# Weights of 32 experts in whole matrices of 4 MB instead of halves of 2 MB, and a last block shared by three engines

## The chip, the core and the metric

The kernel runs on one core of a Trainium2 chip. The core has TensorE (PE in the profile: matrix products into PSUM), VectorE (DVE), ScalarE (ACT), GpSimd (POOL), SyncE (SP, which here only issues DMAs), and 16 DMA engines between the chip's main memory and SBUF, its on-chip memory. The metric is the device time of one execution in microseconds. Shown times are medians of three runs. The profile comes from one more execution.

## The reference

One decoder block over 256 tokens of width 2048, all in float32:

```
h = RMSNorm(x);  q, k, v, u = h @ W_in
a = windowed attention(q, k, v);  s = diagonal SSM + GELU + half-GLU(u)
x = x + concat(RMSNorm(a), RMSNorm(s)) @ W_out
t = RMSNorm(x)
for each of 32 experts e (4 groups of 8; each token goes to 2 experts of 1 group):
    hid = silu(t @ w_gate[e]) * (t @ w_up[e]) * weight[token, e]     # w_gate, w_up: 2048 x 512
    x  += hid @ w_down[e]                                            # w_down: 512 x 2048
out = RMSNorm(x)
```

The weights of the experts are 32 x 3 matrices of 4 MB (4.19 million bytes), 402.7 MB in all, and every one is read once.

## The kernel before, in words

The mixer part (projection, attention, SSM, output projection) takes the first 400 us or so. Then the routing is worked out on the chip: each token's two experts are found, the tokens are sorted by expert, and a matmul with a selection matrix gathers them into `h_sorted` (line 1509). From there on the experts are worked through in order, each on a window of 64 sorted rows. Where an expert has more than 64 rows, a loop of extra blocks follows behind the 32; in this data that loop runs no times.

One block of an expert has four parts on TensorE:

- gate and up (lines 1546 and 1547): 16 chunks of the depth, each a matmul of the 64 rows with 512 columns of w_gate (into the upper half of bank 0) and one with w_up (into the lower half). The two run side by side. A float32 matmul stands as two rows in the profile.
- turn (line 1560): four transposes of the hidden values. They wait for ScalarE's silu (line 733) and VectorE's product of gate and up (`gate`, line 1191), and ScalarE copies the result to SBUF (line 737).
- combine (lines 1581 and 1582): the output rows of the block before are put back to their tokens by a matmul with a 0/1 matrix, four column blocks for each of two token blocks b. The values are split into a high and a low part (`y_hi` on ScalarE, line 740; `y_lo` on VectorE, line 1206). VectorE adds each result to the residual `x1` (`add_rows`, line 1198). Four PSUM banks are used, so the combine of token block 1 waits for the adds of token block 0 (semaphore `summed`).
- down (line 1569): the hidden values times w_down, 16 matmuls.

TensorE's order within a block is gate and up, combine b = 0, turn, combine b = 1, down. VectorE's order is gate, eight adds, the 0/1 matrix of this block (lines 1201 and 1203), the two `y_lo`. GpSimd copies the next window of 64 rows (`hs`, line 486) when gate and up are over.

SBUF holds a ring of six slots of 2 MB. Each expert matrix is fetched as two halves: GATE_A, UP_A, GATE_B, UP_B, DOWN_A, DOWN_B, each a DMA of 128 partitions with one run of 16 KB. SP issues a piece when TensorE has counted the slot free on `ring_consumed` (`refill`, line 381). TensorE waits for each piece's semaphore where it is first used. For expert 1 two pieces go to an extra pair of slots (`side`).

The end of the kernel is the combine of the last block, the sums of squares (line 762), the root (line 764), the final scale by 1/rms and g_final on VectorE (line 1234), and four stores of 512 KB (line 423).

## Time and profile before

| | |
|---|---|
| median of three runs | 1379.66 us (1375.43 to 1381.63) |
| the profiled execution | 1378.85 us, span 1377.0 us |
| TensorE busy | 1237.3 us, 90% of the span |
| VectorE, ScalarE, GpSimd busy | 481.6, 264.2, 70.1 us |
| chain that ended last | DMA 45%, PE 44%, DVE 4%, ACT 3% |
| read from main memory | 451 MB |

The span goes from the first instruction to the last; the execution's own time is 1.85 us more. The page cuts the span into 40 slices of 34.4 us and gives for each what the DMA engines moved. A DMA share of 1.0 means that all 16 engines have a packet in hand all the time. PEclk is the granted clock of TensorE: 1.0 is 2.4 GHz, 0.5 is 1.2 GHz. In the timeline an end of a matmul is modelled, so starts are the safer numbers.

### The profile page before, as it was taken

The numbers are of one execution on the slowest core, as the hardware profiler recorded it, in microseconds if no ns is written. First come the engines' busy times: TensorE is split into PE (matmuls) and PEld (weight loads), VectorE is DVE, ScalarE is ACT, GpSimd is POOL, SyncE is SP. The second block draws the span as 40 slices with busy tenths as digits, with TensorE's granted clock in tenths as the row PEclk, the third lists the DMA queues.
The fourth block names the chain that finished last, engine by engine and source line by source line (L and its number), as shares of the span: only waits on it lengthen the run. The fifth ranks groups of instructions, "written<-read, shape, count | busy, mean of one in ns | idle before, by whom it ended". The sixth has DMA issues, their size and how long they took to land.

```text
span 1377.0 us, 15476 instructions
## 1 busy us (share of the span) xinstructions
PE 1237.3 (90%) x5850; PEld 655.0 (48%) x5850; DVE 481.6 (35%) x831; ACT 264.2 (19%) x483; POOL 70.1 (5%) x77
## 2 busy tenths in 40 slices
PE   6898989799999999989988998989898989899886
PEld 6787977588876333333333333333333333333332
DVE  6574633545643222232222332222232222332225
ACT  4517343443423000000000000000000000000002
POOL 3202000000000000000000000000000000000000
PEclk9887999899999999999999999999999999999997
DMA  6411462165375899999999999999999999999992
GB/s 227 134 61 62 91 142 74 61 244 202 142 329 242 361 429 428 428 427 429 429 428 428 429 429 428 429 428 429 427 429 429 428 427 429 429 428 428 428 430 109
DMA packets 62953, 454.26 MB, mean 330 GB/s; under 512 B 5547, under 2 KB 26316, under 8 KB 37708
## 3 DMA queue, kind: packets, MB, share of 16 engines
q1 hardware_dynamic: 61772, 452.88, 80.5%
q10 hardware_dynamic: 1152, 0.98, 0.2%
q8 instruction: 20, 0.33, 0.1%
q14 instruction: 9, 0.07, 0.0%
HBM read 451.35 MB, written 2.49 MB: 330 GB/s over the span
## 4 chain that ended last, share of the span: by engine, by line
DMA 45%; PE 44%; DVE 4%; ACT 3%; issue 2%; SPq 1%; DVEq 0%; ACTq 0%
DMA ring_mem<-in_w_up 42%; PE psum L1546 18%; PE psum L1274 6%; PE psum L1569 2%; PE psum L1439 2%; PE psum L1441 2%; PE psum L1440 2%; PE psum L1314 2%; PE psum L1421 2%; PE psum L1547 1%; DMA arena<-bias_skew 1%; DMA ring_mem<-in_w_in 1%; PE psum L1509 1%; SPq L381 1%; ACT ring_mem L604 1%
## 5 line engine op out<-in xcount | busy, mean ns | idle before, releaser
L1546 PE MATMUL psum<-ring_mem,arena 128*64 128x512 f32 x1008 | 462.2, 613 | 62.0 <-DMA ring_mem<-in_w_up 62.0
L1547 PE MATMUL psum<-ring_mem,arena 128*64 128x512 f32 x1008 | 463.3, 615 | 0.0
L1546 PEld LDWEIGHTS psum<-ring_mem,arena 128*64 128x64 f32 x1008 | 138.8, 141 | 357.3 <-issue 357.2
L1569 PE MATMUL psum<-ring_mem,arena 128*64 128x512 f32 x1024 | 239.4, 622 | 0.5 <-issue 0.5
L1191 DVE SCALAR_TENSOR_TENSOR arena<-psum,arena 64x512 f32<-64x512 f32 x32 | 24.2, 757 | 484.7 <-ACT arena L733 484.5
L1198 DVE TENSOR_TENSOR arena<-psum,arena 128x512 f32<-128x512 f32 x256 | 156.0, 682 | 1.9 <-PE psum L1582 0.9
L1569 PEld LDWEIGHTS psum<-ring_mem,arena 128*64 128x64 f32 x1024 | 73.7, 143 | 150.4 <-issue 150.4
L1547 PEld LDWEIGHTS psum<-ring_mem,arena 128*64 128x64 f32 x1008 | 138.8, 141 | 0.0
L1274 PE MATMUL psum<-arena,ring_mem 128*128 128x256 f32 x512 | 116.4, 389 | 2.3 <-DMA ring_mem<-in_w_in 2.3
L733 ACT ACTIVATE arena<-psum,arena 64x512 f32<-64x512 f32 x32 | 21.9, 685 | 484.7 <-PE psum L1547 484.7
L1274 PEld LDWEIGHTS psum<-arena,ring_mem 128*128 128x128 f32 x512 | 99.8, 196 | 16.9 <-DMA ring_mem<-in_w_in 2.5
L1206 DVE TENSOR_TENSOR y_lo<-psum,y_hi 128x512 fp32r<-128x512 f32 x64 | 41.2, 686 | 186.2 <-ACT y_hi L740 186.2
L1581 PE MATMUL psum<-y_hi,place_part 64*128 64x512 f32 x256 | 93.2, 475 | 2.4 <-DVE y_lo L1206 2.1
L740 ACT CAST y_hi<-psum 128x512 fp32r<-128x512 f32 x64 | 34.4, 589 | 304.5 <-PE psum L1569 304.5
L486 POOL COPY arena<-arena 128x1024 f32 x31 | 32.7, 1056 | 884.3 <-PE psum L1547 835.5
L1582 PE MATMUL psum<-y_lo,place_part 64*128 64x512 f32 x256 | 77.2, 398 | 0.0
L1581 PEld LDWEIGHTS psum<-y_hi,place_part 64*128 64x128 f32 x256 | 36.1, 185 | 63.8 <-DVE arena L1198 34.1
L1439 PE MATMUL psum<-w_parts,parts 128*128 128x512 f32 x128 | 50.5, 395 | 0.5 <-DVE w_parts L1021 0.5
L1441 PE MATMUL psum<-w_parts,parts 128*128 128x512 f32 x128 | 49.9, 390 | 0.0
L1440 PE MATMUL psum<-w_parts,parts 128*128 128x512 f32 x128 | 49.8, 389 | 0.0
L1560 PE MATMUL psum<-ident,arena 128*128 128x128 f32 x128 | 24.3, 313 | 23.7 <-DVE arena L1191 23.7
L1021 DVE TENSOR_TENSOR w_parts<-ring_mem,w_parts 128x2048 fp32r<-128x2048 f32 x16 | 36.0, 2295 | 15.0 <-ACT w_parts L676 15.0
(320 smaller groups left out, 1021.5 us busy)
## 6 DMA issues: line engine op xcount, KB each, us to landing
ring_mem<-in_w_down SPq DMA_DIRECT2D x64, 2048.0 KB, 18.1
ring_mem<-in_w_gate SPq DMA_DIRECT2D x63, 2048.0 KB, 16.1
ring_mem<-in_w_up SPq DMA_DIRECT2D x63, 2048.0 KB, 20.5
ring_mem<-in_w_in SPq DMA_DIRECT2D x9, 2048.0 KB, 9.5
ring_mem<-in_w_out SPq DMA_DIRECT2D x8, 2048.0 KB, 7.9
arena<-in_x SPq DMA_DIRECT2D x4, 1024.0 KB, 6.1
ring_mem<-in_w_glu SPq DMA_DIRECT2D x2, 2048.0 KB, 7.7
arena<-bias_skew SPq DMA_DIRECT2D x8, 256.0 KB, 14.4
```

The costliest lines, as they stand in the source:

```text
L1021: TT(w_lo[k % 2][:, half, :], slot3(n % PRE, 8)[:, half, :], w_hi[k % 2][:, half, :], ALU.subtract).then_inc(w_lo_ready, 1)
L1198: TT(xs, psum[:, 4 + n, :], xs, ALU.add).then_inc(summed, 1)
L1206: TT(y_lo[:, h, :], psum[:, 2 + h, :], y_hi[:, h, :], ALU.subtract).then_inc(y_lo_ready, 1)
L1274: last = mm(psum[:, proj_bank(n), T * m:T * m + T], w[:, k, P * m:P * m + P], hT[:, k, :], start=(k == 0), stop=(k == DC - 1))
L1439: mm(o, mix_hi[:, c0 + c, t], hi[:, c, :], start=(c == 0), stop=False)
L1440: mm(o, mix_hi[:, c0 + c, t], lo[:, c, :], start=False, stop=False)
L1441: last = mm(o, mix_lo[:, c0 + c, t], hi[:, c, :], start=False, stop=(c == 7))
L1546: g = mm(psum[0:64, 0, :], rows[:, 8 * half + c, :], wg[:, c, :], start=st, stop=sp_)
L1547: u = mm(psum[64:128, 0, :], rows[:, 8 * half + c, :], wu[:, c, :], start=st, stop=sp_)
L1569: last = mm(psum[64 * (n % 2):64 * (n % 2) + 64, 2 + n // 2, :], hid[:, 2 * half + c, :], w[:, c, 512 * n:512 * n + 512], start=(half == 0 ...
L1581: mm(psum[:, 4 + n, :], place[ps, P * b:P * b + P], y_hi[ps, n // 2, :], start=True, stop=False)
L1582: mm(psum[:, 4 + n, :], place[ps, P * b:P * b + P], y_lo[ps, n // 2, :], start=False, stop=True).then_inc(comb_mm, 1)
```

## The change

- Each expert matrix is one DMA of 4 MB, 128 partitions with one run of 32 KB. Four slots of 4 MB (`wide`) take the place of the ring of six and of `side`. The slots are used in turn, (3e + t) mod 4 for matrix t of expert e, so that TensorE's loop body now holds four experts, three stand ahead of the loop and four behind it.
- SP issues GATE of expert e when down of e - 2 is over (`rows_mm`), and UP and DOWN of e when gate and up of e - 1 are over (`gu_done`).
- TensorE waits for the whole GATE and the whole UP ahead of an expert's first matmul. Combine b = 0 stands behind chunk 12 of gate and up; three of the four combines of b = 1 stand ahead of turn, the fourth behind it. Down runs output half by output half.
- The first expert's pieces come in the order gate and up (chunks 0 to 7), gate and up (8 to 15), down. Its row scales are copied in two parts, the first at the end of VectorE's routing tables.
- The last expert comes in quarters: gate and up of chunks 0 to 3, 4 to 7, 8 to 11 and 12 to 15 (rows of 8 KB) and down in two halves by output column (rows of 4 KB).
- The end: the last combine goes by output half into six banks, its loops are reordered, the square root's table is loaded ahead, and the final scale is shared: columns 1024 to 2047 on VectorE, columns 0 to 1023 by GpSimd (times g_final) and ScalarE (times 1/rms).
- The fillers `keep_busy` on TensorE ahead of the routing go from 6 and 3 matmuls to 4 and 2.

```diff
-        side = [view(M0 + SLOT * k, [SLOT]) for k in range(2)]
+        wide = [view(2 * SLOT * k, [2 * SLOT]) for k in range(WIDE)]
...
+        def slot_of(r, t):
+            return (3 * r + t) % WIDE
+        LAST_ROWS = [(h, b, g) for h in range(2) for b in range(TB) for g in range(2)]
+        LAST_BANKS = (4, 5, 6, 7, 0, 1, 4, 5)
...
+            def fetch(t, slot, e, first=0):
+                if t == DOWN:
+                    src = down_of(e, 0, D, first)
+                else:
+                    src = chunks_of(("w_gate", "w_up")[t], e, 0, DC, first)
+                sp.dma_start(wide[slot].rearrange("p (c n) -> p c n", c=4 if t == DOWN else DC), src).then_inc(wide_landed[slot], 16)
...
+            def fetch_expert(m, r, i=0, first=0):
+                e = 4 * m + r
+                sp.wait_ge(rows_mm, 8 * i + (2 * e - 2))
+                fetch(GATE, slot_of(r, GATE), 4 * i, e)
+                sp.wait_ge(gu_done, 4 * i + e)
+                fetch(UP, slot_of(r, UP), 4 * i, e)
+                fetch(DOWN, slot_of(r, DOWN), 4 * i, e)
...
             sp.wait_ge(w_lo_ready, 2 * N_OUT)
-            piece_of(0, DOWN_A)
-            piece_of(0, DOWN_B)
+            fetch_rows(0, 0, 0, 0, 8, wide_landed[0])
             sp.wait_ge(consumed, NPRE - 1)
-            piece_of(0, GATE_A)
-            piece_of(0, UP_A)
+            fetch_rows(1, 0, 0, 8, 8, wide_landed[1])
             sp.wait_ge(consumed, NPRE)
-            piece_of(0, GATE_B)
-            piece_of(0, UP_B)
+            fetch(DOWN, 2, 0)
             sp.wait_ge(gather_mm, DC)
...
+            fetch(GATE, slot_of(1, GATE), 1)
+            sp.wait_ge(half_done, 1)
+            fetch(UP, slot_of(1, UP), 1)
+            sp.wait_ge(gu_done, 1)
+            fetch(DOWN, slot_of(1, DOWN), 1)
+            fetch_expert(0, 2)
...
+            with sp.Fori(0, NE // 4 - 2) as i:
+                for r in range(4):
+                    fetch_expert(1, r, i)
+            for r in range(3):
+                fetch_expert(NE // 4 - 1, r)
+            sp.wait_ge(rows_mm, 2 * LAST - 2)
+            for q in range(2):
+                fetch_rows(slot_of(3, GATE), SLOT * q, LAST, 4 * q, 4, late_landed[GATE] if q % 2 else wide_landed[slot_of(3, GATE)])
...
+            for b in range(TB):
+                pool.wait_ge(summed, 8 * nx + (8 * NE + 2 * b + 2))
+                pool.tensor_tensor(result[:, b, 0:1024], x1[:, b, 0:1024], g_fin[0], ALU.mult).then_inc(gained, 1)
...
-                sc.wait_ge(consumed, RING * block_no + (NPRE + 4))
+                sc.wait_ge(gu_done, block_no + 1)
-                sc.wait_ge(consumed, RING * block_no + (NPRE + 6))
                 for h in range(2):
+                    sc.wait_ge(rows_mm, 2 * block_no + (h + 1))
...
+            nc_s.activation(stat[:, 26:27], half_pi[:, :], ACT.Sqrt).then_inc(fin_root, 1)
+            for b in range(TB):
+                sc.wait_ge(fin_rstd, b + 1)
+                sc.wait_ge(gained, b + 1)
+                nc_s.activation(result[:, b, 0:1024], result[:, b, 0:1024], ACT.Copy, scale=stat[:, 30 + b:31 + b]).then_inc(fin_first, 1)
...
-            v.wait_ge(scales_mm, 1)
-            nv.tensor_copy(row_scales[:, :, :], psum[:, 2, 0:2 * NE * XM].rearrange("p (m n) -> p m n", n=2 * NE)).then_inc(scales_out, 1)
...
+            v.wait_ge(scales_mm, 1)
+            nv.tensor_copy(row_scales[:, 0, :], psum[:, 2, 0:2 * NE]).then_inc(scales_out, 1)
...
+            v.wait_ge(scales_out, 1)
             gate(0, row_scales[64:128, 0, NE:NE + 1])
+            v.wait_ge(scales_mm, 2)
+            nv.tensor_copy(row_scales[:, 1:XM, :], psum[:, 2, 2 * NE:2 * NE * XM].rearrange("p (m n) -> p m n", n=2 * NE)).then_inc(routed, 1)
+            v.wait_ge(routed, 1)
...
-                    STT(result[:, b, cols], x1[:, b, cols], stat[:, 30 + b:31 + b], g_fin[:, cols], ALU.mult, ALU.mult).then_inc(fin_ready, 1)
+            for b in range(TB):
+                v.wait_ge(fin_root, b + 2)
+                nv.reciprocal(stat[:, 30 + b:31 + b], stat[:, 28 + b:29 + b]).then_inc(fin_rstd, 1)
+                v.wait_ge(fin_rstd, b + 1)
+                STT(result[:, b, 1024:D], x1[:, b, 1024:D], stat[:, 30 + b:31 + b], g_fin[1], ALU.mult, ALU.mult).then_inc(fin_ready, 1)
...
-            keep_busy(6)
+            keep_busy(4)
...
-            keep_busy(3)
+            keep_busy(2)
...
+            def gate_up(chunks, wg, wu, rows, fresh=False):
+                for i, c in enumerate(chunks):
+                    if fresh:
+                        pe.wait_ge(gather_act, max(c + 1, 11))
+                    mm(psum[0:64, 0, :], rows[:, c, :], wg[:, i, :], start=(c == 0), stop=(c == DC - 1))
+                    last = mm(psum[64:128, 0, :], rows[:, c, :], wu[:, i, :], start=(c == 0), stop=(c == DC - 1))
+                return last
...
+            def down_half(slot_rows, h):
+                for c in range(4):
+                    for g in range(2):
+                        last = mm(psum[64 * g:64 * g + 64, 2 + h, :], hid[:, c, :], slot_rows[:, c, 512 * g:512 * g + 512],
+                                  start=(c == 0), stop=(c == 3))
+                last.then_inc(rows_mm, 1)
...
+            def combine_first(block_no):
+                pe.wait_ge(summed, 8 * block_no + 8)
+                pe.wait_ge(y_lo_ready, 2 * block_no + 2)
+                pe.wait_ge(place_ready, block_no + 1)
+                combine(block_no, 0, range(4))
+
+            def hidden(block_no, prev):
+                combine(prev, 1, range(3))
                 turn(block_no)
-                combine(block_no - 1, 1)
-                down(block_no)
+                combine(prev, 1, range(3, 4))
+
+            def expert(block_no, prev, slots, landed_at):
+                pe.wait_ge(hs_ready, block_no)
+                wg, wu = (as_rows(wide[slots[t]], DC) for t in (GATE, UP))
+                for t in (GATE, UP):
+                    pe.wait_ge(wide_landed[slots[t]], landed_at[t])
+                gate_up(range(12), wg, wu, hs)
+                combine_first(prev)
+                gate_up(range(12, DC), wg[:, 12:, :], wu[:, 12:, :], hs).then_inc(gu_done, 1)
+                hidden(block_no, prev)
+                pe.wait_ge(wide_landed[slots[DOWN]], landed_at[DOWN])
+                down(block_no, slots[DOWN])
+
...
             first_rows = h_sorted[:, :, 0:CAP]
-            gate_and_up_half(FIRST, 0, first_rows)
+            pe.wait_ge(wide_landed[0], 32)
+            gate_up(range(8), *rows_of(0, 0, 8), first_rows, fresh=True).then_inc(half_done, 1)
             pe.wait_ge(scales_ready, 6)
-            for m in range(XM):
-                last = scales(m)
-            last.then_inc(scales_mm, 1)
-            gate_and_up_half(FIRST, 1, first_rows)
+            scales(0).then_inc(scales_mm, 1)
+            pe.wait_ge(wide_landed[1], 32)
+            gate_up(range(8, DC), *rows_of(1, 0, 8), first_rows, fresh=True).then_inc(gu_done, 1)
...
+            for m in range(1, XM):
+                last = scales(m)
+            last.then_inc(scales_mm, 1)
             turn(0)
             pe.wait_ge(routed, 1)
-            down(0)
-            expert(FIRST_SIDE)
-            with pe.Fori(2, NE) as e:
-                expert(e)
+            pe.wait_ge(wide_landed[2], arrivals(0, 0, DOWN))
+            down(0, 2)
+            for r in range(1, 4):
+                expert_of(0, r)
+            with pe.Fori(1, NE // 4 - 1) as m:
+                for r in range(4):
+                    expert_of(m, r)
```

On TensorE, the end of a block (expert 1 before, expert 3 after; both stand ahead of the loop). Lines 1581/1582 and 1617/1618 are combine, 1560 and 1596 turn, 1569 and 1602 down. Before:

```order
L1560 MATMUL psum<-ident,arena 128x128 [waits gated]
L1560 MATMUL psum<-ident,arena 128x128 x3
L1581 MATMUL psum<-y_hi,place_part 128x512 [waits summed]
L1582 MATMUL psum<-y_lo,place_part 128x512
...
L1569 MATMUL psum<-ring_mem,arena 64x512 [waits ring0_landed,hid_ready]
L1569 MATMUL psum<-ring_mem,arena 64x512 x7
L1569 MATMUL psum<-ring_mem,arena 64x512 [waits ring1_landed]
L1569 MATMUL psum<-ring_mem,arena 64x512 x7
```

After:

```order
L1617 MATMUL psum<-y_hi,place_part 128x512 [waits summed]
L1618 MATMUL psum<-y_lo,place_part 128x512
...
L1596 MATMUL psum<-ident,arena 128x128 [waits gated]
L1596 MATMUL psum<-ident,arena 128x128 x3
L1617 MATMUL psum<-y_hi,place_part 128x512 [waits summed]
L1618 MATMUL psum<-y_lo,place_part 128x512
L1602 MATMUL psum<-arena 64x512 [waits hid_ready,wide3_landed]
L1602 MATMUL psum<-arena 64x512 x15
```

Three combines, each waiting for one of VectorE's adds, moved from behind the turn to ahead of it, and down waits for one landing instead of two.

On SP, one expert's issues in the loop. Before (in the order of the loop: the second half of gate and up and the two halves of down of one expert, then the first halves of the next but one):

```order
L381 ISA [waits ring_consumed]
L381 DMA ring_mem<-in_w_gate 128x4096
L384 REGISTER_ALU
L381 DMA ring_mem<-in_w_up 128x4096 [waits ring_consumed]
...
L381 DMA ring_mem<-in_w_down 128x4096
L384 REGISTER_ALU
L381 DMA ring_mem<-in_w_down 128x4096 [waits ring_consumed]
```

After:

```order
L395 ISA [waits rows_mm]
L395 DMA ring_mem<-in_w_gate 128x8192
L406 REGISTER_ALU
L395 DMA ring_mem<-in_w_up 128x8192 [waits gu_done]
L395 DMA ring_mem<-in_w_down 128x8192
```

Six issues with a wait each became three with two waits, and UP now waits for the end of the whole gate and up of the expert before.

## Rows read from the trace of the kernel before

**Rows 1.** Page, section 2: GB/s that the DMA engines moved, by slice of 34.4 us.
```profile
GB/s 227 134 61 62 91 142 74 61 244 202 142 329 242 361 429 428 428 427 429 429 428 428 429 429 428 429 428 429 427 429 429 428 427 429 429 428 428 428 430 109
```

**Rows 2.** Windows: stretch, length, each engine's busy time; last PEclk, DMA share, GB/s.
```profile
14.00:24.00 10.00, 7.70 (x31) 6.46 (x30) 9.30 (x32) 8.85 (x15) 0.00 (x0) 0.83 1.10 348
300.00:308.00 8.00, 8.00 (x53) 7.22 (x52) 1.40 (x2) 3.04 (x2) 1.14 (x2) 1.00 1.05 395
600.00:1340.00 740.00, 664.17 (x2914) 250.30 (x2912) 191.71 (x325) 53.29 (x100) 26.36 (x25) 0.96 1.01 429
```

**Rows 3.** Timeline of one block: start, duration, engine, line.
```profile
906.56 0.59 PE L1546 MATMUL psum<-ring_mem,arena 128*64 128x512 f32 x1
...
907.12 0.50 PE L1581 MATMUL psum<-y_hi,place_part 64*128 64x512 f32 x2
...
907.92 0.40 PE L1582 MATMUL psum<-y_lo,place_part 64*128 64x512 f32 x2
...
908.94 4.88 DVE L1198 TENSOR_TENSOR arena<-psum,arena 128x512 f32<-128x512 f32 x8
...
908.97 0.75 PE L1560 MATMUL psum<-ident,arena 128*128 128x128 f32 x4 [0.65 <-DVE arena L1191]
...
909.69 0.50 PE L1581 MATMUL psum<-y_hi,place_part 64*128 64x512 f32 x1
909.75 0.37 ACT L737 COPY arena<-psum 128x256 f32<-128x256 f32 x1 [1.74 <-PE psum L1560]
...
912.15 7.09 PE L1569 MATMUL psum<-ring_mem,arena 128*64 128x512 f32 x32
...
919.07 0.59 PE L1546 MATMUL psum<-ring_mem,arena 128*64 128x512 f32 x1
...
925.50 0.59 PE L1546 MATMUL psum<-ring_mem,arena 128*64 128x512 f32 x1
```

**Rows 4.** Windows again, four short stretches (columns as in rows 2).
```profile
895.70:898.40 2.70, 0.01 (x1) 0.03 (x1) 0.00 (x0) 0.00 (x0) 0.00 (x0) 1.00 1.01 431
898.90:902.20 3.30, 3.30 (x10) 1.21 (x8) 0.00 (x0) 0.00 (x0) 0.00 (x0) 0.51 0.99 422
...
936.40:939.70 3.30, 3.06 (x12) 1.74 (x12) 3.27 (x7) 0.37 (x1) 0.00 (x0) 1.00 1.01 432
939.80:943.10 3.30, 3.30 (x9) 1.00 (x10) 2.44 (x5) 0.00 (x0) 0.00 (x0) 0.50 1.02 432
```

**Rows 5.** TensorE's waits from 600 to 1340 us: total, times, longest.
```profile
PE psum L1546 <- DMA ring_mem<-in_w_up: 59.5, 36, 2.7
```

**Rows 6.** The first experts: issue list, timeline, one stretch without transfers.
```profile
arena<-in_w_gate SPq DMA_DIRECT2D x1, 2048.0 KB, 7.2
...
426.85 0.33 SPq L398 DMA_DIRECT2D arena<-in_w_gate  x1
...
433.77 3.79 PE L1514 MATMUL psum<-ssm_params,rank_onehot 128*128 128x64 f32 x32
...
450.67 9.21 PE L1569 MATMUL psum<-ring_mem,arena 128*64 128x512 f32 x32 [0.51 <-issue]
...
471.00:475.00 4.00, 3.74 (x22) 1.31 (x17) 0.37 (x1) 0.68 (x1) 1.05 (x1) 1.00 0.24 53
```

**Rows 7.** Timeline of the end, from the last down on.
```profile
1352.62 7.09 PE L1569 MATMUL psum<-ring_mem,arena 128*64 128x512 f32 x32
...
1360.37 1.29 DVE L1206 TENSOR_TENSOR y_lo<-psum,y_hi 128x512 fp32r<-128x512 f32 x2 [5.29 <-ACT y_hi L740]
...
1362.55 4.88 DVE L1198 TENSOR_TENSOR arena<-psum,arena 128x512 f32<-128x512 f32 x8 [0.90 <-PE psum L1582]
...
1368.15 2.48 DVE L1234 SCALAR_TENSOR_TENSOR ring_mem<-arena,stat 128x1024 f32<-128x1024 f32 x2
...
1369.46 4.73 SPq L423 DMA_DIRECT2D out_block<-ring_mem  x4
```

**Rows 8.** Timeline: the second group of fillers ahead of the gather.
```profile
408.10 2.82 PE L1492 MATMUL psum<-arena,ident 128*128 128x512 f32 x6
```

More of the change, by code:

```diff
@@ L410, in _ @@
-            for k in range(GATE_B, RING):
-                refill(NE - 1, NE - 1, k)
+            fetch(GATE, slot_of(1, GATE), 1)
[4 more added lines that the diff above has]
+            fetch_expert(0, 2)
+            sp.wait_ge(routed, 1)
+            for h in range(2):
+                sp.dma_start(g_fin[h], a["g_final"][1024 * h:1024 * h + 1024].partition_broadcast(P)).then_inc(gfin_in, 16)
@@ L412, in _ @@
+            for h in range(2):
+                slot = slot_of(3, DOWN)
+                sp.dma_start(wide[slot][:, SLOT * h:SLOT * h + SLOT].rearrange("p (c n) -> p c n", c=4), down_of(LAST, 1024 * h, 1024)
+                             ).then_inc(late_landed[DOWN] if h else wide_landed[slot], 16)
             sp.wait_ge(routed, 1)
@@ new lines, in expert_of, with last_expert @@
+            def expert_of(m, r):
+                block_no = 4 * m + r
+                expert(block_no, block_no - 1, [slot_of(r, t) for t in range(3)], [arrivals(m, r, t) for t in range(3)])
+            def last_expert():
+                pe.wait_ge(hs_ready, LAST)
+                for q in range(4):
+                    t = GATE if q < 2 else UP
+                    slot = slot_of(3, t)
+                    if q % 2:
+                        pe.wait_ge(late_landed[t], 32)
+                    else:
+                        pe.wait_ge(wide_landed[slot], arrivals(NE // 4 - 1, 3, t) + 16)
+                    last = gate_up(range(4 * q, 4 * q + 4), *rows_of(slot, SLOT * (q % 2), 4), hs)
+                    if q == 2:
+                        combine_first(LAST - 1)
+                last.then_inc(gu_done, 1)
+                hidden(LAST, LAST - 1)
+                pe.wait_ge(hid_ready, NE)
+                slot = slot_of(3, DOWN)
+                for h in range(2):
+                    if h:
+                        pe.wait_ge(late_landed[DOWN], 16)
+                    else:
+                        pe.wait_ge(wide_landed[slot], arrivals(NE // 4 - 1, 3, DOWN))
+                    down_half(as_rows(wide[slot][:, SLOT * h:SLOT * h + SLOT], 4), h)
@@ L1613, in _ @@
                 with pe.Fori(0, nx) as j:
-                    expert(j + NE)
-            pe.wait_ge(summed, 8 * nx + 8 * NE)
-            for b in range(TB):
-                combine(nx + (NE - 1), b)
+                    expert(j + NE, j + (NE - 1), range(3), [16 * j + (n + 16) for n in EXTRA])
+            pe.wait_ge(place_ready, nx + NE)
+            for i, (h, b, g) in enumerate(LAST_ROWS):
+                if i in (0, 4):
+                    pe.wait_ge(y_lo_ready, 2 * nx + (2 * NE - 1 + h))
+                if i == 0:
+                    pe.wait_ge(summed, 8 * nx + 8 * NE)
+                if i >= 6:
+                    pe.wait_ge(summed, 8 * nx + (8 * NE + i - 5))
+                ps = slice(64 * g, 64 * g + 64)
+                o = psum[:, LAST_BANKS[i], :]
+                mm(o, place[ps, P * b:P * b + P], y_hi[ps, h, :], start=True, stop=False)
+                mm(o, place[ps, P * b:P * b + P], y_lo[ps, h, :], start=False, stop=True).then_inc(comb_mm, 1)
 def t5_onehot():
```

163 lines of the change are left out of this document (65 added, 98 removed).

## The prediction

> **What bounds the kernel now.** I read the page's slices first. From the 15th slice on the DMA engines move 427 to 430 GB/s in every slice but the last [rows 1]. That is the stage of the experts, and it takes two thirds of the time. The windows say the same: 429 GB/s over 740 us, with TensorE busy for 664 us of them [rows 2]. One expert is 12.58 MB, so a block takes 29.3 us of transfers.
>
> Next I added up TensorE's own block from the timeline [rows 3]. The starts at 919.07 and 925.50 are 15 steps apart, so a step is 0.43 us, and gate and up have 31 steps, 13.3 us. From the last of them (906.56) to down (912.15) are 5.6, and from down to the next block (919.07) 6.9. Together 25.8 us at the full clock. Two things fill the rest. TensorE waits for pieces, 59.5 us in 25.2 blocks, 2.4 us each [rows 5]. And the mean granted clock is 0.96 [rows 2], with two levels: 0.51 in the stretch behind a wait of 2.7 us, where 10 matmul rows start in 3.3 us [rows 4]. A mean of 0.96 is some 8% of the time at 1.2 GHz, 2.3 us of a block, and costs half of that, 1.2 us. 25.8 + 2.4 + 1.2 = 29.4: the block is explained, DMA is the bound, and TensorE has 2.4 us to spare.
>
> The clock also fell behind a stretch in which TensorE counted as 93% busy: from 936.4 to 939.7, which held the combines that wait for VectorE, and then 0.50 [rows 4]. So thin work brings the low level too, not only a wait.
>
> **The stream of weights.** Rows of 1 KB move at 348 GB/s, rows of 2 KB at 395, rows of 16 KB at 429 [rows 2]. Per engine these are 47.1 ns for 1 KB and 611 ns for 16 KB: 9.4 ns for each row and 27.2 bytes per ns. The 2 KB row would then be 387 GB/s; it is 395, so the fit is good to 2%. A row of 32 KB follows as 1214 ns, 432 GB/s, and 4 MB as 9.72 us in place of 9.79. No row shows 32 KB: if a long row has no such gain, 9.79 stays; if all of it were gone, 9.63. I take 9.72.
>
> **TensorE's block after the change.** The diff moves more than the DMAs. Combine b = 0 goes into gate and up: 1.2 us (907.12 to the end of the pair at 907.92 and one step) [rows 3]. It no longer lies beside silu and gate, during which TensorE now has nothing, since the three combines of b = 1 that stand ahead of turn each wait for an add, and VectorE adds only after gate. From the last gate and up matmul: adds begin at +2.4, the first combine at +3.1, the third at +4.35 (the adds are 0.61 apart, 4.88 for 8), turn at +4.95, the copy of hidden values ends 1.15 behind turn's start, down at +6.2. The block becomes 13.3 + 1.2 + 6.2 + 6.9 = 27.6 us, 1.8 more than before. With the 1.2 for the low clock it is 28.8 against 29.2 of transfers (3 x 9.72). The cover shrinks from 2.4 to 0.4 us. If it is gone, each 0.1 us costs 2.8 us over 28 blocks.
>
> A new wait stands in the stream: UP of e + 1 is issued when gate and up of e are over, 14.6 us after UP of e landed, or 16.3 with one low stretch (10 rows in 3.3 us where 18 would fit, 1.65 us lost). Behind UP of e the queue holds DOWN of e and GATE of e + 1, 19.4 us. An issue on an idle queue needs 2.3 us beyond its transfer (7.2 to landing for 2 MB, 4.9 of transfer) [rows 6]; 1.4 of it I put ahead of the data. 16.3 + 0.15 + 1.4 = 17.9, less than 19.4, so the stream holds. On SP nothing else is queued behind that wait but DOWN, which needs the same event.
>
> **The start.** I count from a = 426.85, the first issue for expert 1 [rows 6]. GATE of 1 goes out there in both kernels. In the changed one only a quarter of the row scales' 3.79 us stands between the halves of expert 0, and VectorE's tables no longer wait for them, so down of 0 starts at an estimated a + 20.3 where it started at a + 23.8 (450.67). It ends at 27.2, gate and up of 1 at 41.8. The four transfers GATE 1, UP 1, DOWN 1, GATE 2 are through at 1.4 + 38.9 = 40.3; UP 2 flows from 43.3. That is a gap of 3.0 us, much as the gap from 471 to 475 that exists now [rows 6]. UP of expert 30 lands at a + 2.3 + 89 x 9.72 + 3.0 + 2.4 (g_final) = a + 872.8.
>
> The fillers lose 6 of 18 rows, of which 6 take 2.8 us [rows 8]. TensorE then waits for VectorE there instead, so at most 1 us is won ahead of a, and thinner work may bring the low clock into the gather, up to 0.8 lost. I take -0.2.
>
> **The end.** Behind UP of 30 TensorE has two whole blocks, 55.2 us, and I put 1.5 low stretches on them: 57.7. The quarters of the last expert don't help: they land by a + 912, when TensorE is still on block 30. So the last down ends at t0 = a + 930.5. Now it is 1359.71 = a + 932.9 [rows 7]. Gain 2.4.
>
> From t0 to the end are 17.3 us now: adds from +2.8 (both y_lo first) to +7.7, the last scale of VectorE from +11.6, four stores [rows 7]. After the change only one y_lo is left (0.65 less and 0.6 of a cast), so adds run from about +1.4 to +6.3, the last square to +7.1, root and reciprocal to +7.8, VectorE's two halves of 1.24 to +10.5. ScalarE's copies end about there, if GpSimd's two products are through by +7. The stores then bound it: the first at +9, four of 1.3 us each, and their tail: +15.7. Gain 1.6. Bounds: none, if GpSimd or the stores are late, and 4 with no store queued.
>
> **The sum.** 0.2 + 2.4 + 1.6 = 4.2 us less than the profiled execution's 1378.85, so 1374.7; against the median of 1379.66 it would be 1375.5. I say 1375.
>
> **Rivals.**
>
> *TensorE becomes the bound* (chance 0.21). Place: the wait for gate and the thin combines behind it, now 6.2 us long with 2.5 of idling in them. For it: rows 4, where 3.3 us of thin combines or 2.7 of waiting were enough. Against: today's mean of 0.96. It decides when the low clock costs a block over 1.6 us, one stretch in each. With a second stretch in every third block the mean block is 29.7: 0.5 x 28 = 14 us more, 1389. Two in every block would be 30.9 and 1423.
>
> *Instructions are late at the loop's end* (0.14). TensorE's loop body grows from one expert to four; today's branch back costs nothing (down's rows and the 919.07 follow without a gap) [rows 3]. If a body of that length must be fetched anew, five branches back each pay an issue and a landing: 2.3 us by the idle queue, 7.2 by the whole row of the issue list [rows 6], less the 0.4 of cover. 10 to 34 us; at 3 us each, 13 more: 1388.
>
> The Trainium skill speaks for this rival (Runtime: NRT & Kernel Launch, section Instruction fetch mechanics): a taken branch to a target outside the two pages held makes the engine wait for a fetch. No row of this case shows a body of four experts.
>
> *The long rows bring nothing* (0.07): 9.79 stays, 89 x 0.07 = 6.2 more, 1381.
>
> *Both engines have room* (0.20). For it: the wait behind down is where idling costs nothing, and a low stretch that falls there is free. Then the last two blocks take 55.2 (2.5 less), the gather starts early (0.8 less), and transfers a bit faster than my fit, 9.69, give 2.7 and the end 0.5: 1368.5. Against: TensorE hardly waits there now.
>
> By the Trainium skill (DMA: Bandwidth & Descriptors, section Specifications) the fabric's ceiling is 435 GB/s. By it 4 MB would take 9.64 us at best, 89 x 0.08 = 7 us less on the stream, an estimate; the trace's 429 lies 1.4% below it.
>
> **Chances and range.** My forecast has 0.38, with 1370 to 1382 for itself. What this measurement can tell from no change is about 0.5%, 6.9 us, so faster means under 1372.8 and slower over 1386.6. Faster: 0.12 of the forecast's and 0.19 of the last rival, 0.31. Slower: 0.17 of TensorE's bound, 0.11 of the fetch, 0.02 of the rest, 0.30. The same: 0.39. The range of 1367 to 1396 leaves out the worse half of the two slower rivals.
>
> **What would show it.** In the profile after: slices of 431 to 432 GB/s; issues of 4 MB in the list; a block of 29.2 us with waits for UP under 1 us; 6.2 us from the last gate and up matmul to down; a gap near a + 40; t0 to the end 15.7 us. If slices fall to 420 and waits for DMA vanish, TensorE is the bound. Gaps of some us in front of every fourth block with no DMA behind them would be the fetch. PEclk under 0.94 in the slices would show that I have the low clock too cheap.

## The result, and the profile after

The changed kernel took 1424.38 us (median of four runs, 1421.27 to 1431.33) beside 1379.39 for the kernel before: a ratio of 1.034 between the means, 95% interval 1.029 to 1.038. The forecast was 1375, the range ended at 1396. The change is 45 us slower.

The page of the profile after begins with two lines to read together: the granted clock and the GB/s of 40 slices of 35.7 us.

```profile
PEclk9796999699999998889999889999889999889997
GB/s 223 125 74 44 108 129 118 51 202 218 156 257 338 384 438 424 411 415 419 415 413 394 412 412 411 411 415 392 412 414 414 414 414 396 411 411 411 408 341 60
```

After slices of 438 and 424 the slices of this stage lie at 408 to 419 GB/s (three at 392 to 396), where [rows 1] had 428, and the clock is at 8 or 9 tenths. Who waits for whom is in the next three views: the windows (columns as in rows 2), TensorE's waits and SP's waits of the stage.

```profile
600.00:1340.00 740.00, 678.50 (x2789) 240.70 (x2790) 191.33 (x317) 53.41 (x96) 25.15 (x25) 0.89 0.97 409
```
```profile
PE psum L1617 <- DVE arena L1240: 62.7, 25, 2.5
```
```profile
SPq L395 <- PE psum L1602: 353.4, 24, 14.9
SPq L395 <- PE psum L1586: 345.4, 24, 14.7
```

Before, TensorE waited mostly for UP, 59.5 us in total [rows 5], at a mean clock of 0.96 [rows 2]. Now it never waits for a transfer. It waits 25 times, once a block, for VectorE's add (L1240), and the queue waits for TensorE. TensorE is the bound. One block on its timeline:

```profile
905.27 0.59 PE L1585 MATMUL psum<-ring_mem,arena 128*64 128x512 f32 x1
...
905.91 0.33 SPq L395 DMA_DIRECT2D ring_mem<-in_w_up  x1
906.02 0.68 ACT L770 ACTIVATE arena<-psum,arena 64x512 f32<-64x512 f32 x1 [14.52 <-PE psum L1586]
...
906.84 0.76 DVE L1233 SCALAR_TENSOR_TENSOR arena<-psum,arena 64x512 f32<-64x512 f32 x1 [14.62 <-ACT arena L770]
907.63 4.28 DVE L1240 TENSOR_TENSOR arena<-psum,arena 128x512 f32<-128x512 f32 x7
...
908.38 0.49 PE L1617 MATMUL psum<-y_hi,place_part 64*128 64x512 f32 x1 [2.51 <-DVE arena L1240]
...
910.72 1.13 PE L1596 MATMUL psum<-ident,arena 128*128 128x128 f32 x4
...
912.93 8.65 PE L1602 MATMUL psum<-arena 128*64 128x512 f32 x32
...
939.09 0.50 PE L1617 MATMUL psum<-y_hi,place_part 64*128 64x512 f32 x1 [2.51 <-DVE arena L1240]
```

Gate and up end; silu, gate and the first add follow one another, and TensorE stands still for 2.51 us. The next such wait ends 30.71 us later (939.09 less 908.38). Down takes 8.65 us where it took 7.09 [rows 3]. The same stretch by windows:

```profile
905.90:907.30 1.40, 0.00 (x0) 0.00 (x0) 0.46 (x1) 0.68 (x1) 1.05 (x1) 1.00 1.06 281
...
905.90:909.30 3.40, 0.93 (x3) 0.59 (x4) 2.43 (x4) 0.68 (x1) 1.05 (x1) 1.00 0.89 308
909.30:912.70 3.40, 3.40 (x10) 1.73 (x8) 2.61 (x5) 0.37 (x1) 0.00 (x0) 0.50 1.05 453
912.70:916.10 3.40, 3.40 (x9) 1.00 (x10) 1.44 (x3) 0.00 (x0) 0.00 (x0) 0.50 0.74 318
916.10:919.50 3.40, 3.40 (x18) 1.12 (x16) 0.69 (x1) 0.59 (x1) 0.00 (x0) 1.00 1.07 463
```

Behind the hole the clock is at its lower level (1.2 GHz) for 6.8 us: 9 or 10 matmul rows start in 3.4 us, then 18 again. The transfers dip where the hole begins (281 GB/s), since the next UP is requested only at 905.91 and the queue is almost empty by then. The second dip, 318 GB/s behind 912.70, is not explained here.

**Where the 52.5 us of the two profiled executions went** (1431.33 against 1378.85). In this and the following tables a is the first issue for expert 1 and t0 the end of the last down, both from the timeline.

| part | before | after | difference |
|---|---|---|---|
| to the last group of L1457 (now L1506) | 398.35 | 407.68 | +9.3 |
| from there to the gather | 12.99 | 12.11 | -0.9 |
| gather to a | 15.51 | 15.50 | 0 |
| a to t0 | 932.85 | 977.80 | +44.9 |
| t0 to the end of the span | 17.3 | 16.4 | -0.9 |

The rows of the first two lines, from the timelines of the kernel before and of the changed one:

```profile
398.35 1.95 PE L1457 MATMUL psum<-wr,arena 128*128 128x36 f32 x16 [0.87 <-DVE arena L1055]
...
411.34 15.48 PE L1509 MATMUL psum<-sel_part,x_parts 128*128 128x512 f32 x64 [0.42 <-DVE sel_part L1126]
```
```profile
407.68 1.95 PE L1506 MATMUL psum<-wr,arena 128*128 128x36 f32 x16 [0.88 <-DVE arena L1098]
...
419.79 15.47 PE L1558 MATMUL psum<-sel_part,x_parts 128*128 128x512 f32 x64 [1.27 <-DVE sel_part L1169]
```

The +9.3 says nothing about the change: it lies ahead of it, and in later kernels with the same early part a lies anywhere from 418.5 to 437.2. I compare a to t0 below, which leaves that out.

### The profile page after: what moved, and what is told of

Same layout as the page of the kernel before. It is cut to its first block, busy times and chain, and to the rows that moved or that the text cites. A ratio compares the mean times of both kernels' runs of the same rounds, so it can differ in the third digit from the quotient of the medians.

```text
span 1429.5 us, 14807 instructions
## 1 busy us (share of the span) xinstructions
PE 1293.8 (91%) x5844; PEld 660.4 (46%) x5844; DVE 485.1 (34%) x830; ACT 269.4 (19%) x486; POOL 74.1 (5%) x79
## 4 chain that ended last, share of the span: by engine, by line
PE 83%; ACT 5%; DVE 5%; DMA 4%; issue 2%; DVEq 1%; SPq 0%; ACTq 0%
PE psum L1585 31%; PE psum L1602 18%; PE psum L1323 6%; PE psum L1617 6%; PE psum L1618 4%; PE psum L1596 2%; PE psum L1488 2%; PE psum L1490 2%; PE psum L1489 2%; PE psum L1363 2%; PE psum L1470 2%; DVE arena L1240 1%; ACT arena L770 1%; DMA arena<-bias_skew 1%; DMA ring_mem<-in_w_in 1%
## 5 line engine op out<-in xcount | busy, mean ns | idle before, releaser
L1585 PE MATMUL psum<-ring_mem,arena 128*64 128x512 f32 x768 | 338.7, 594 | 0.3 <-DMA ring_mem<-in_w_up 0.3
L1586 PE MATMUL psum<-ring_mem,arena 128*64 128x512 f32 x768 | 338.7, 594 | 0.0
L1602 PE MATMUL psum<-ring_mem,arena 128*64 128x512 f32 x768 | 205.5, 696 | 0.6 <-ACT arena L774 0.6
L1585 PEld LDWEIGHTS psum<-ring_mem,arena 128*64 128x64 f32 x768 | 103.1, 137 | 215.3 <-issue 215.3
L1617 PE MATMUL psum<-y_hi,place_part 64*128 64x512 f32 x248 | 109.3, 551 | 77.8 <-DVE arena L1240 77.8
L1240 DVE TENSOR_TENSOR arena<-psum,arena 128x512 f32<-128x512 f32 x248 | 154.0, 684 | 34.7 <-PE psum L1618 33.8
L1602 PEld LDWEIGHTS psum<-ring_mem,arena 128*64 128x64 f32 x768 | 61.2, 162 | 138.7 <-issue 138.0
L1248 DVE TENSOR_TENSOR y_lo<-psum,y_hi 128x512 fp32r<-128x512 f32 x64 | 44.3, 692 | 224.4 <-ACT y_hi L777 224.4
L1617 PEld LDWEIGHTS psum<-y_hi,place_part 64*128 64x128 f32 x248 | 40.9, 209 | 159.7 <-DVE arena L1240 123.1
L1586 PE MATMUL psum<-arena 128*64 128x512 f32 x256 | 112.9, 594 | 0.0
L1585 PE MATMUL psum<-arena 128*64 128x512 f32 x256 | 112.9, 594 | 0.0
L1586 PEld LDWEIGHTS psum<-ring_mem,arena 128*64 128x64 f32 x768 | 103.1, 137 | 0.0
L1618 PE MATMUL psum<-y_lo,place_part 64*128 64x512 f32 x248 | 95.0, 478 | 0.0
L777 ACT CAST y_hi<-psum 128x512 fp32r<-128x512 f32 x64 | 37.5, 586 | 277.8 <-PE psum L1602 277.8
L1602 PE MATMUL psum<-arena 128*64 128x512 f32 x256 | 68.9, 698 | 0.0
L1585 PEld LDWEIGHTS psum<-arena 128*64 128x64 f32 x256 | 34.4, 137 | 71.3 <-issue 71.3
L1488 PE MATMUL psum<-w_parts,parts 128*128 128x512 f32 x128 | 51.5, 403 | 0.5 <-DVE w_parts L1064 0.5
## 6 DMA issues: line engine op xcount, KB each, us to landing
ring_mem<-in_w_up SPq DMA_DIRECT2D x22, 4096.0 KB, 12.2
arena<-in_w_gate SPq DMA_DIRECT2D x8, 4096.0 KB, 15.7
arena<-in_w_up SPq DMA_DIRECT2D x8, 4096.0 KB, 12.2
```

Of the source, the lines that this page charges most:

```text
L777: nc_s.copy(y_hi[:, h, :], psum[:, 2 + h, :]).then_inc(y_hi_ready, 1)
L1240: TT(xs, psum[:, 4 + n, :], xs, ALU.add).then_inc(summed, 1)
L1248: TT(y_lo[:, h, :], psum[:, 2 + h, :], y_hi[:, h, :], ALU.subtract).then_inc(y_lo_ready, 1)
L1488: mm(o, mix_hi[:, c0 + c, t], hi[:, c, :], start=(c == 0), stop=False)
L1585: mm(psum[0:64, 0, :], rows[:, c, :], wg[:, i, :], start=(c == 0), stop=(c == DC - 1))
L1586: last = mm(psum[64:128, 0, :], rows[:, c, :], wu[:, i, :], start=(c == 0), stop=(c == DC - 1))
```

## Experiments

All are read by the ratio to the kernel before, by a to t0, and by the windows from 600 to 1300 us. The ratio compares with runs of the kernel before that were taken beside those of the experiment (medians 1377.8 us for e1 to e4, 1380.4 for e5 to e8, 1378.7 for e9 to e12), so it is a better measure than the difference of two times. a to t0, GB/s and the clock come from a single execution each. For reference, the kernel before has 429 GB/s and clock 0.96 there, the changed one 410 and 0.89.

| kernel | ratio (95%) | a to t0 | GB/s | clock |
|---|---|---|---|---|
| changed | 1.034 (1.029-1.038) | 977.8 | 410 | 0.89 |
| e1 old order | 1.004 (1.000-1.008) | 938.1 | 425 | 0.96 |
| e2 turn first | 1.015 (1.010-1.021) | 949.0 | 424 | 0.92 |
| e3 fill | 1.009 (1.006-1.013) | 949.3 | 425 | 1.00 |
| e4 adds first | 1.020 (1.014-1.026) | 955.0 | 415 | 0.95 |
| e5 before, new order | 1.037 (1.032-1.043) | 984.2 | 410 | 0.89 |
| e6 old order, halves | 0.994 (0.991-0.997) | 929.9 | 431 | 0.96 |
| e7 fill of 3, halves | 0.993 (0.990-0.997) | 930.6 | 431 | 1.00 |
| e8 adds first, halves | 0.992 (0.988-0.996) | 927.0 | 430 | 0.97 |
| e9 as e8, rows of 16 KB | 0.996 (0.993-0.999) | 931.4 | 428 | 0.96 |
| e10 changed, halves | 1.035 (1.029-1.042) | 979.9 | 410 | 0.89 |
| e11 b = 0 at the end | 0.999 (0.995-1.003) | 931.5 | 431 | 0.92 |
| e12 fill behind down | 1.098 (1.091-1.105) | 1068.0 | 376 | 0.90 |

### Is it the order, and is it the clock?

**e1_old_order.** TensorE's old order in the changed kernel:

```diff
-                combine(prev, 1, range(3))
                 turn(block_no)
-                combine(prev, 1, range(3, 4))
+                combine(prev, 1, range(4))
...
-                gate_up(range(12), wg, wu, hs)
+                gate_up(range(DC), wg, wu, hs).then_inc(gu_done, 1)
                 combine_first(prev)
-                gate_up(range(12, DC), wg[:, 12:, :], wu[:, 12:, :], hs).then_inc(gu_done, 1)
```

> The changed kernel with TensorE's old order in a block: all 16 chunks of gate and up, then the four combines b = 0, turn, the four combines b = 1, down. Everything else as changed. Clock theory (in the changed kernel the 2.5 us of waiting and the thin combines behind it lower TensorE's clock for two stretches of every block, which makes TensorE the bound at 30.7 us a block): the block is 25.8 us at full clock, DMA is the bound again at 29.2 to 29.4 us, GB/s in the slices 427 to 432, TensorE waits for DMA again 2 to 4 us a block, 1372 to 1382 us. Rival, the stream (4 MB slots freed at two events per block leave the queue empty, 409 GB/s whatever TensorE does): still 30.7 us a block, 1420 to 1426, and TensorE waits about 4 us a block for DMA.

1383.81 us: 40 of the 45 us are back, and TensorE waits for transfers again. But that is 2 us above the range I gave: the stream ran at 425 GB/s, not 427 or more, and the kernel is still 0.4% over the one before.

**e2_turn_first** and **e11_b0_end** make one half of that edit each: e2 moves turn, e11 moves the combines b = 0.

> The changed kernel with turn ahead of all four combines b = 1; the combines b = 0 stay behind chunk 12. TensorE's wait behind gate and up is then for gate alone (1.7 to 1.8 us in place of 2.5), down starts 4.9 us behind the last gate and up matmul in place of 6.2 at full clock: 26.3 us a block and the low stretches. Clock theory: one to two stretches of 1.65 us each, so 28 to 29.6, near the bound of 29.3 by DMA: 1376 to 1392 us, clock 0.91 to 0.95. If the position of the combines b = 0 alone did the harm (nothing left to cover silu and gate), two full stretches stay and it is at the upper end; the stream rival: 1424.

> The changed kernel with only the combines b = 0 moved back behind gate and up; three combines b = 1 stay ahead of turn. They cover 1.2 of the 2.5 us that TensorE waits there; 1.3 are left, and the three thin combines follow; 26.4 us a block at full clock. If the idle time itself lowers the clock, less of it gives one low stretch a block: 28.1, under the bound by DMA, 1378 to 1390. If the thin combines are enough, two stretches stay: 29.7, 1390 to 1400. e2, the other half of the old order, measured 1396.

e2 took 1395.94, a little over its range, e11 1376.93, a little under its own. TensorE's waits in e11:

```profile
PE psum L1617 <- DVE arena L1240: 33.2, 24, 1.4
PE psum L1585 <- DMA ring_mem<-in_w_up: 4.1, 6, 1.7
```

With four combines in the hole 1.4 us of it remain, the clock rises from 0.89 to 0.92, and the block is short enough for the stream, which runs at 431 GB/s. Undoing this half alone took 46 us from a to t0, undoing the other 29: moving the combines b = 0 into gate and up was the costlier half of the edit. The clock alone doesn't explain it, since it is 0.92 in both; e2 also asks for UP later than e11, as the combines b = 0 stand inside gate and up there, and the next part shows what a late request costs.

**e3_fill** and **e12_fill_behind** leave the order as changed and add matmuls whose result nobody reads. e3 puts five into the hole; e12 puts three behind down.

```diff
+                for _ in range(5):
+                    mm(psum[:, 1, :], ident[:, :], slot_row.rearrange("p k t -> p (k t)"), start=True, stop=True)
                 combine(prev, 1, range(3))
```

> The changed kernel with five matmuls of 128x512 without use, into the bank that turn writes next, ahead of the first combine b = 1: they fill about 2.2 of the 2.5 us in which TensorE waits there, and move nothing else. They add work and no time at full clock. Clock theory: the two low stretches go or become one, the block falls from 30.7 to 29.2-29.4 (27.6 at full clock under 29.2 of transfers), clock 0.94 or more, 1376 to 1390 us. Rival, length (the order makes TensorE's block 30.7 long by its instructions and waits, the clock is a reading only): no change, 1420 to 1430. Rival, the stream: no change either.

> The changed kernel with the three matmuls without use of e7 put behind down, where TensorE never waits, in place of in its wait (UP whole, as changed). A control for the fill: the work is the same as in e7, the hole stays. Clock theory: the low stretches stay, two a block, and 2.6 us are added: 33.3 us a block, clock 0.90, 1500 to 1510. Rival, any added matmul holds the clock up, wherever it stands: 30.2 us a block at full clock, 1405 to 1415.

e3, timeline and windows:

```profile
915.38 4.56 PE L1628 MATMUL psum<-arena,ident 128*128 128x512 f32 x10
...
919.87 0.50 PE L1617 MATMUL psum<-y_hi,place_part 64*128 64x512 f32 x2
...
922.33 7.09 PE L1602 MATMUL psum<-ring_mem,arena 128*64 128x512 f32 x32
```
```profile
600.00:1340.00 740.00, 725.76 (x3134) 278.19 (x3132) 195.86 (x324) 55.00 (x99) 26.17 (x25) 1.00 1.00 423
```

Each matmul counts twice (x10), so five take 4.5 us, not 2.2: they overfill the hole by 2 us, and e3 took 1390.91, just above its range. Even so the kernel is 33 us faster than the changed one, at a clock of 1.00 and with down back at 7.09. TensorE does more, waits less and is done sooner. e12 took 1511.80: the same kind of work beside the hole, and it is paid in full:

```profile
PE psum L1617 <- DVE arena L1240: 52.7, 21, 2.5
```

The 90 us more from a to t0 are 2.9 in each of 31 blocks, about what three such matmuls take, and the total is a little above the range of 1500 to 1510. e3 excludes that the block is long by its instructions alone, e12 that added work holds the clock up wherever it stands. The hole lowers the clock.

**e5_before_new_order** puts the new order, and nothing else, into the kernel before (2 MB transfers, its own ring).

> The kernel before (2 MB transfers, 16 KB rows, its ring) with only TensorE's new order in a block: combines b = 0 behind chunk 12, three combines b = 1 ahead of turn. Theory, order and clock: two low stretches in each block again, TensorE the bound at 30.7 us, no wait for DMA left, clock 0.89 to 0.90 between 600 and 1340 us, about 31 x 1.35 = 42 us slower than before: 1410 to 1425. Rival, the order only hurts together with the 4 MB slots: within 5 us of before.

1429.48, 4.5 us above the range. The windows and the only group of waits:

```profile
600.00:1300.00 700.00, 641.83 (x2653) 226.88 (x2650) 174.27 (x292) 48.59 (x91) 24.09 (x23) 0.89 1.00 410
```
```profile
PE psum L1584 <- DVE arena L1198: 58.2, 23, 2.5
```

The whole loss is there without wide slots, long rows or a loop body of four experts.

**e4_adds_first** takes another way: VectorE adds b = 0 ahead of gate, while chunks 12 to 15 run.

```diff
+                add_rows(e - 1, [0])
                 gate(e, scale_at[64:128, bass.ds(e + NE, 1)])
-                add_rows(e - 1)
+                add_rows(e - 1, [1])
```

> The changed kernel with VectorE's four adds of b = 0 ahead of gate in place of behind it, TensorE's order as changed. The adds end while chunks 12 to 15 run, the first combines b = 1 start right behind the last gate and up matmul, TensorE waits only 0.9 us for gate and 0.4 for the copy, down starts 3.3 us behind the last gate and up matmul: 24.7 us a block at full clock. Clock theory: DMA is the bound with room to spare, 29.2 to 29.4 us a block, 1370 to 1380 us, waits for DMA 4 us a block. The stream rival: 1420 or more, with 6 us of waits for DMA a block.

The hole shrank to 0.7 us (0.9 expected), but the kernel took 1403.24. The theory of the clock had no explanation for that, nor for e1's 425 GB/s. Windows and waits of e4:

```profile
600.00:1300.00 700.00, 602.70 (x2679) 220.66 (x2674) 181.25 (x301) 51.81 (x93) 24.16 (x23) 0.95 0.98 415
```
```profile
PE psum L1587 <- DMA ring_mem<-in_w_up: 61.5, 17, 5.2
PE psum L1587 <- DMA arena<-in_w_up: 19.3, 6, 3.9
```

Both sides wait for each other. TensorE waits up to 5.2 us for UP, and yet the DMA share is 0.98, not 1.00.

### Why a shorter block slowed the stream

Timeline of TensorE (and its next request on SP) in e1, behind a wait of 3.2 us:

```profile
957.24 1.08 PE L1585 MATMUL psum<-ring_mem,arena 128*64 128x512 f32 x1 [3.23 <-DMA arena<-in_w_up]
958.12 1.06 PE L1585 MATMUL psum<-ring_mem,arena 128*64 128x512 f32 x1
...
972.88 0.33 SPq L395 DMA_DIRECT2D ring_mem<-in_w_up  x1
```
```profile
946.00:970.00 24.00, 20.77 (x88) 7.06 (x88) 4.72 (x9) 1.17 (x2) 0.00 (x0) 0.93 1.01 436
970.00:974.00 4.00, 3.98 (x22) 1.45 (x18) 0.19 (x1) 0.68 (x1) 0.99 (x1) 1.00 0.93 401
974.00:978.00 4.00, 3.38 (x14) 1.88 (x16) 3.97 (x7) 0.37 (x1) 0.07 (x1) 0.96 0.97 393
```

The wait lowers the clock, the low stretch now falls into gate and up (0.88 us between starts, not 0.43), they end late, and UP of the next expert is requested at their end: 15.6 us behind their start instead of 14. There the stream dips from 436 to 401 and 393 GB/s. In e4, where the combines b = 0 lie inside gate and up as well, the same chain is plainer:

```profile
937.94 1.11 PE L1587 MATMUL psum<-arena 128*64 128x512 f32 x1 [4.30 <-DMA ring_mem<-in_w_up]
...
954.84 0.33 SPq L395 DMA_DIRECT2D arena<-in_w_up  x1
```
```profile
953.90:955.90 2.00, 2.00 (x12) 0.69 (x8) 0.13 (x1) 0.68 (x1) 0.92 (x1) 1.00 0.53 147
```

UP is requested 16.9 us behind the start, and around the request the DMA engines stand at a share of 0.53. A TensorE that has more room waits longer, then runs gate and up slower, and asks later.

The packet records of the traces (600 to 1300 us, packets of 16 and 32 KB) show where the rate goes. In e1 206 packets took over 15% longer than the usual 1.21 us (0.61 for 16 KB); their excess adds up to 7.7 us per DMA engine, and almost all of it lies within 6 us behind a request for UP. The engines are hardly ever without a packet (2.6 us of 700); the packets there are slower. e2 and e3 have 10.4 and 9.0 us of such excess, so they too paid for the late request beside the clock. In e4 it is 10.8 us, and the engines are without a packet for some 16 us besides.

The remedy to test is an earlier request. UP goes out as two halves of 2 MB, the first as soon as chunks 0 to 7 are over:

```diff
-                sp.wait_ge(gu_done, 4 * i + e)
-                fetch(UP, slot_of(r, UP), 4 * i, e)
+                sp.wait_ge(gate_half, 4 * i + (e - 1))
+                for h in range(2):
+                    if h:
+                        sp.wait_ge(gu_done, 4 * i + e)
+                    slot = slot_of(r, UP)
+                    sp.dma_start(wide[slot][:, SLOT * h:SLOT * h + SLOT].rearrange("p (c n) -> p c n", c=8),
+                                 chunks_of("w_up", 4 * i, 8 * h, 8, e)).then_inc(wide_landed[slot] if h else up_first, 16)
```

> e1 (old order in a block, wide slots) with UP of the next expert fetched as two halves of 2 MB (16 KB rows), the first one as soon as chunks 0 to 7 of gate and up are over, 6.6 us earlier than now; the rest stays 4 MB with 32 KB rows. Theory, late refill: in e1 the one request that waits for the end of gate and up comes when the queue is almost dry, packets of 32 KB right behind it take 1.5 to 2.1 us in place of 1.21, and the rate is 424 instead of 432 GB/s. Then here: 430 to 432 GB/s from 600 to 1340 us, 12 us less than e1's profile, 1368 to 1374 us, faster than before. Rival, the long rows: packets of 32 KB are slow now and then for a reason of their own: 424 to 426 GB/s as in e1, 1380 to 1384.

> e4 (VectorE adds b = 0 ahead of gate) with UP in two halves as in e6. TensorE is far from the bound here, so the time is the stream alone: late refill explains e4's 416 GB/s and its gaps of about 1 us (the request for UP comes late because gate and up run at the low clock behind each wait for DMA) and here they go: 430 to 432 GB/s, 1368 to 1376. If they have another reason: 416 to 420 GB/s and 1395 to 1405 as e4.

> The changed kernel's order, three matmuls of 128x512 without use (2.6 us) where TensorE waits behind gate and up (five took 4.3 us and made TensorE's block 29.0 us long), and UP in two halves as in e6. Clock and refill together: clock 0.97 or more, TensorE's block 27.6 to 27.8 us, DMA the bound at 430 to 432 GB/s, 29.1 to 29.3 us a block, 1368 to 1376. If the refill is not the matter 424 GB/s and 1382 to 1390. If three matmuls leave the clock low: 1395 or more.

All three came as the late refill says: 1372.68, 1370.93 and 1372.09 us, at 431, 430 and 431 GB/s, and each has only 8 slow packets left, with an excess of 0.2 us. Windows of e6 and of e8:

```profile
600.00:1300.00 700.00, 631.17 (x2772) 228.16 (x2769) 182.62 (x307) 53.08 (x95) 25.31 (x24) 0.96 1.00 431
```
```profile
600.00:1300.00 700.00, 616.93 (x2782) 219.63 (x2778) 188.25 (x312) 53.46 (x96) 25.21 (x24) 0.97 1.00 430
```

e8 differs from e4 in nothing else and is 28 us shorter from a to t0. e8's TensorE has the most room, waits 2.8 us a block for UP (66 us in 23.9 blocks), and it no longer matters. e6 to e8 are faster than both kernels, than the one before by under 1%; e8 has the lowest ratio, 0.992, but the intervals don't tell the three apart. The edit splits the request for UP and makes it earlier; no run splits it alone. But e11 asks for UP whole, has its requests in time (24 slow packets, 0.7 us) and 431 GB/s, so a request of 4 MB does no harm by its size.

**e10_after_halves**, the converse: the changed kernel with the early request alone.

> The changed kernel with nothing but UP in two halves, the first requested after chunk 8 (its order in a block stays as changed). Clock theory: TensorE is the bound at two low stretches a block, so an earlier request changes nothing: 30.7 us a block, 409 GB/s, clock 0.89, no wait for DMA, 1418 to 1428. Rival, late refill as a cause of the slower time by itself: 1400 or less.

1426.06, 410 GB/s. So the late request is not what makes the changed kernel slow; TensorE was late there anyway. The two effects show one at a time: the clock binds first, the request only once TensorE has room.

**e9_rows16** sends e8's gate and down as rows of 16 KB too.

> e8 (the fastest so far) with every request of 4 MB sent as two of 2 MB, one behind the other: rows of 16 KB in place of 32 KB for gate and down as well, the same slots, the same events, the same order of bytes but for down (two chunks each). Row length alone: in e8 a packet of 32 KB takes 1217 ns and one of 16 KB 615, 1% less per byte. Theory, the row counts: 426 to 428 GB/s in place of 430, from the first request for expert 1 to the end of the last down 933 us in place of 927, 6 us (0.4%) more than e8. Rival, fewer and longer rows bring nothing beside the earlier request: same time as e8 within 2 us, same rate.

1373.11: 428 GB/s against 430, and 4.4 us more from a to t0 where 6 were expected. The intervals of the ratios, 0.996 and 0.992, overlap, so the times alone don't prove it. The rate of the two traces does point to a gain from long rows, a small one.

## Why the prediction was wrong, step by step

**What bounds the kernel before: right.** e8 shows the reading from the other side: TensorE waits 2.8 us a block there, more than before, and a to t0 is only 5.8 us shorter than before, at 430 GB/s against 429.

**The step that failed: TensorE's block after the change.** Its own sum was 27.6 us at full clock, "with the 1.2 for the low clock it is 28.8". The first number holds: the block measured 30.7 (30.67 by 31 blocks from 462.2 to 1413.09), the two low stretches account for some 3.0 (1.46 between the last gate and up matmul and down, 912.93 less 905.27 being 7.66 where 6.2 was forecast; 1.56 in down), and 27.7 is left. The second number was carried over unchanged from a kernel that has no such hole. The text itself counted "6.2 us long with 2.5 of idling" and had both rows that price it: 2.7 us of waiting, then 0.51, and thin combines, then 0.50 [rows 4]. The hole stands in every block, so its price had to be charged to every block. With one low stretch (1.65) the block would have been 29.3, at the bound of 29.2; two were paid, forecast as 30.9 and measured as 30.7. So the failed term is the 1.2 us for the low clock, where 3.0 were measured, and with it the conclusion that DMA stays the bound.

**The rival that came true** is the first, and at its second price: "Two in every block would be 30.9 and 1423"; measured were 30.7 and 1424. The rows already held both things that the new order puts into every block, a wait of 2.7 us and thin combines, each with a low stretch behind it, and I gave the rival 0.21 and cut the range at 1396. The evidence against it, today's mean of 0.96, came from waits of another length in another place: 36 waits with a mean of 1.7 us [rows 5]. The Trainium skill describes the same pattern (TensorE: Matmul & The Clock Gate, section HAM oscillation — how this bites in real kernels): in a matmul kernel that waits 3 to 5 us for a DMA in each turn of its loop, TensorE starts slow again in every iteration, and the cost is paid each time instead of once. The trace agrees in that: 25 waits, and 0.89 over the stage; but the waits here are for VectorE and only 2.5 us long.

**The stream of weights: half right.** The rate of long rows was sized well: 432 forecast, 431 in e6, e7 and e11; a packet of 32 KB was put at 1214 ns, and the median in e1 is 1213 ns. But "the stream holds", with 17.9 us against 19.4, was not safe. In e1 the request came 15.6 us behind the start, with the 1.55 us added 17.2, and the stream dipped nevertheless. The size that failed is the reserve. The issue lists give it as the median time from issue to landing of UP: 12.2 us in the changed kernel (an almost empty queue, every time), 13.7 in e4 (415 GB/s), 14.7 in e11 (431). In e4 single requests land in 12.1 or 12.2 too, so the queue runs empty there at times. e1 has the median of e11, 14.8, but single requests of 13.3 to 13.7. How much must be left in the queue can't be read from these medians.

```profile
ring_mem<-in_w_up SPq DMA_DIRECT2D x17, 4096.0 KB, 12.2
```
```profile
ring_mem<-in_w_up SPq DMA_DIRECT2D x18, 4096.0 KB, 13.7
```
```profile
ring_mem<-in_w_up SPq DMA_DIRECT2D x18, 4096.0 KB, 14.7
```

(the changed kernel, e4 and e11, in this order). Why packets slow behind a late request while the queue is not yet empty, as in e1, is not settled.

**Once neither the hole nor a late request binds, the forecast of the stream stands:** a to t0 was put at 930.5, and e6, e7 and e11 measured 929.9, 930.6 and 931.5 (e8 927.0). The old order by itself, e1, took 938.1.

**The start: right.** From the timeline of the changed kernel:

```profile
435.29 0.33 SPq L395 DMA_DIRECT2D arena<-in_w_gate  x1
...
455.11 7.09 PE L1602 MATMUL psum<-ring_mem,arena 128*64 128x512 f32 x32 [0.55 <-ACT arena L774]
...
477.25 0.33 SPq L395 DMA_DIRECT2D arena<-in_w_up  x1
```
```profile
475.00:479.00 4.00, 2.21 (x12) 0.47 (x8) 0.76 (x1) 0.68 (x1) 1.04 (x1) 1.00 0.52 156
```

Down of 0 starts at a + 19.8 (20.3 forecast), UP of 2 is requested at a + 42.0 (41.8), and the gap lies where it was put, near a + 40. The stretch with the fewer fillers is 0.9 us shorter in this pair of executions, where 0.2 was forecast.

**The end: right in kind, 0.7 us too good.**

```profile
1404.44 8.65 PE L1602 MATMUL psum<-arena 128*64 128x512 f32 x32
...
1413.76 0.69 DVE L1248 TENSOR_TENSOR y_lo<-psum,y_hi 128x512 fp32r<-128x512 f32 x1 [2.74 <-ACT y_hi L777]
...
1415.15 4.88 DVE L1271 TENSOR_TENSOR arena<-psum,arena 128x512 f32<-128x512 f32 x8 [0.70 <-issue]
...
1422.57 2.93 SPq L455 DMA_DIRECT2D out_block<-ring_mem  x4
```

t0 is 1413.09. The adds begin at +2.06 where +1.4 was forecast, and everything behind keeps that distance: the stores at +9.5 (9.0), the end at +16.4 (15.7; 17.3 before). VectorE has 0.70 us of issue between the last y_lo and the first add; the code there reads the number of extra blocks and branches on it, which is my reading and was not tested.

**The other rivals.** Instructions late at the loop's end: no. In the loop of four experts the only wait of the stage is the add's, its longest 2.5 us, SP's requests for UP follow each other every 30.7 us throughout, and e5 loses the same time with a body of one expert. By the Trainium skill (Runtime: NRT & Kernel Launch, section Instruction fetch mechanics) a far branch can stall an engine; in this body of four experts no trace here shows one. Long rows without gain: not borne out, 430 GB/s against 428 in e9, though the gain is small. Room on both sides, forecast at 1368.5: not in the changed kernel; e8 comes nearest, at 1370.93.

## What to carry to other kernels

Price a wait by what it does to TensorE's clock, and price it in every iteration that has it: 2.5 us of waiting in each block cost 3 us more behind it, and filling it with matmuls that nobody needs made the kernel 33 us faster. Before moving work out of a wait on TensorE, ask what will cover that wait afterwards; VectorE's order (adds ahead of gate) was the better place to shorten it. When slots are few and large, request the next transfer from the first half of the slot that comes free, since a request that depends on the end of a stage is late exactly when that stage ran at the low clock.
